# Sums of squares over partitions in a delta rule: one float32 product against two fp32r products of an upper and a lower part

## The edit

The squares are split as the weights are. ScalarE copies them to an fp32r upper part (into KBR and KDR, or KBR, which lie over buffers not in use then), VectorE subtracts that to get the lower part (SQL, or DIR), and TensorE adds two fp32r products with ones, upper and lower, into the same bank. TensorE now waits for VectorE's signals `sql` and `ool`, where it waited for ScalarE's `sq` and `oo`. The matrix of ones moves to the front of the table, and VectorE copies it once in place as fp32r. Some offsets grow by two elements.

```diff
             def delta_net(l):                       # TensorE
                 yield from rest(21 + 8)
-                sq = sc(0, 3072)
-                w.wait_ge(*to("dn_a", l, "sq"))
+                w.wait_ge(*to("dn_v", l, "sql"))
                 for k in range(6):
                     b = side(("dn", l, "ss", k), ("dn_a", l, "ln", k))
-                    mm(b, ones, sq[:, 512 * k:512 * k + 512]).then_inc(*up("dn_p", l, "ss", k))
+                    mm(b, ONER[:, :], (KBR, KDR)[k // 3][:, 512 * (k % 3):512 * (k % 3) + 512], stop=False)
+                    mm(b, ONER[:, :], SQL[:, 512 * k:512 * k + 512], start=False).then_inc(*up("dn_p", l, "ss", k))
...
                 yield from rest(4)
-                w.wait_ge(*to("dn_a", l, "oo"))
+                w.wait_ge(*to("dn_v", l, "ool"))
                 for k in range(3):
                     b = side(("dn", l, "on", k), ("dn_a", l, "on", k))
-                    mm(b, ones, DI[:, 512 * k:512 * k + 512]).then_inc(*up("dn_p", l, "on", k))
+                    mm(b, ONER[:, :], KBR[:, 512 * k:512 * k + 512], stop=False)
+                    mm(b, ONER[:, :], DIR[:, 512 * k:512 * k + 512], start=False).then_inc(*up("dn_p", l, "on", k))
...
             def delta_net(l):                       # ScalarE
                 yield from rest(21)
-                act(sc(0, 3072), sc(4662, 3072), ACT.Square, "dn_a", l, "sq")
+                act(sc(0, 3072), sc(4662, 3072), ACT.Square)
+                act(KBR[:, :], sc(0, 1536), ACT.Copy, "dn_a", l, "sqh", 0)
+                act(KDR[:, :], sc(1536, 1536), ACT.Copy, "dn_a", l, "sqh", 1, lag=1)
...
                 out_of(1)
-                act(DI, OC, ACT.Square, "dn_a", l, "oo")
+                act(DI, OC, ACT.Square)
+                act(KBR[:, :], DI, ACT.Copy, "dn_a", l, "oo")
                 yield from rest(4)
...
             def delta_net(l):                       # VectorE
-                yield from rest(21 + 8)
+                yield from rest(21 + 1)
+                for k, hi in enumerate((KBR, KDR)):
+                    yield
+                    w.wait_ge(*to("dn_a", l, "sqh", k))
+                    tt(SQL[:, 1536 * k:1536 * k + 1536], sc(1536 * k, 1536), hi[:, :].bitcast(F32), ALU.subtract,
+                       *(("dn_v", l, "sql") if k else ()), lag=k)
+                yield from rest(5)
...
-                yield from rest(9)
+                yield from rest(4)
+                w.wait_ge(*to("dn_a", l, "oo"))
+                tt(DIR[:, :], DI, KBR[:, :].bitcast(F32), ALU.subtract, "dn_v", l, "ool")
+                yield from rest(5)
                 w.wait_ge(*to("dn_a", l, "onr"))
...
             def block1(l):                          # VectorE
+                if not l:
+                    w.wait_ge(*to("head"))
+                    copy(ONER[:, :], tbl("ones"))
                 zero(HB[:, :, 0:30])
```

More of the change, by code:

```diff
@@ L156, in table_order @@
 def table_order():
-    first = ["eps", "norm_w", "ones", "ident", "invf", "b_conv_w", "b_conv_b", "c_conv_w", "c_a_log", "c_dt_bias"]
+    first = ["ones", "norm_w", "eps", "ident", "invf", "b_conv_w", "b_conv_b", "c_conv_w", "c_a_log", "c_dt_bias"]
     return first + [n for n in list(const_columns()) + CHAN + ROW if n not in first]
@@ L257, in program @@
         tb_at = nc.sbuf_base - 4 * NT
+        tab_at = nc.sbuf_base - 4 * NT
         SM = ctx.enter_context(nc.sbuf_tensor("SM", [128, 1056], F32))
@@ L332, in sbank @@
             return PS[:, 2048 + 512 * i:2560 + 512 * i]
-        ident, ones = tbl("ident"), tbl("ones")
-        NH, NM = AT["ones"] + 128, AT["c_dt_bias"] + 12
+        ONER = nc.alloc_sbuf_tensor_at("ONER", [128, 128], F32R, offset=tab_at + 4 * AT["ones"])
+        ident, ones = tbl("ident"), ONER[:, :].bitcast(F32)
+        NH, NM = AT["eps"] + 1, AT["c_dt_bias"] + 12
         DIAG = pair(SM[:, 704:960])
@@ L344, in program @@
         CQ, CK, CV = sc(4662, 1536), sc(4662 + 1536, 1536), sc(4662 + 3072, 1536)
-        o0 = 4662 + 4608
+        o0 = 4664 + 4608
         KB, EG, DS, DI, KD = (sc(o0 + 1536 * k, 1536) for k in range(5))
@@ L350, in program @@
         RV, RW, U2, WT, OC = KB, CV, TT_, XX, DS
-        HB = sc(16950, 1144).rearrange("p (m c) -> p m c", m=4)
-        CFT = sc(16950, 1024)
+        HB = sc(16952, 1144).rearrange("p (m c) -> p m c", m=4)
+        CFT = sc(16952, 1024)
         QK, AV, KR, QT, KT2 = QA[:, 0:2048], QA[:, 2048:2560], sc(2048, 1024), sc(3584, 1536), sc(5120, 1024)
@@ L373, in program @@
               UL1)
+        SQL = over("SQL", 4096, [128, 3072], F32R)
+        KBR = over("KBR", 4096 + o0, [128, 1536], F32R)
+        DIR = over("DIR", 4096 + o0 + 3 * 1536, [128, 1536], F32R)
+        KDR = over("KDR", 4096 + o0 + 4 * 1536, [128, 1536], F32R)
         MIX = QA[:, 0:1024].rearrange("p (j t) -> p j t", j=4)
```

## The computation

```python
def l2_norm(x):
    return x * lax.rsqrt(jnp.sum(x * x, axis=-1, keepdims=True) + EPS)

def gated_deltanet(qkv_raw, b_raw, a_raw, conv_w, a_log, dt_bias):
    ...
    q, k, v = jnp.split(qkv, 3, axis=-1)
    q = l2_norm(q.reshape(bsz, T, C_HEADS, C_HEAD_DIM))
    k = l2_norm(k.reshape(bsz, T, C_HEADS, C_HEAD_DIM))
    ...
    return gated_delta_rule_chunked(q, k, v, g, beta)

def first_block(...):
    for l in range(DEPTH):
        h = rms_norm(x, norm_w[l])
        p = h @ w_in[l]
        ...
        ob = conformer_conv_module(ub, ...) * jax.nn.silu(zb)
        oc = gated_deltanet(qkv_c, b_c, a_c, ...)
        oc = rms_norm(oc, c_onorm_w[l]) * jax.nn.silu(zc...)
        y = jnp.concatenate([oa, ob, oc], axis=-1)
        x = x + y @ w_out[l]
```

## The kernel as it stood

| what | value |
|---|---|
| time, median of 3 | 2366.91 us (2366.69 to 2366.96) |
| the profiled execution's own time | 2367.18 us |
| its span in the trace | 2365.4 us |
| TensorE matmul (PE) busy | 2346.3 us, 99% |
| VectorE (DVE) busy | 1675.6 us, 71% |
| ScalarE (ACT) busy | 1283.1 us, 54% |
| chain of waits that ended last, by engine | PE 97%, DVE 2%, ACT 1% |
| mean granted clock of TensorE | 0.997 |

### One profiled run, no edit

One profiled execution on the slowest core, in us unless ns is written; L12 is line 12 of the kernel. 1 busy time (PEld: TensorE's weight loads), 2 busy tenths in 40 slices (PEclk: granted clock), 3 DMA queues, 4 the chain that ended last, 5 costly groups with the idle time before them and its releaser, 6 DMA issues.

```text
span 2365.4 us, 35787 instructions
## 1 busy us (share of the span) xinstructions
PE 2346.3 (99%) x15332; PEld 2091.4 (88%) x15332; DVE 1675.6 (71%) x1922; ACT 1283.1 (54%) x1434; POOL 0.2 (0%) x4
## 2 busy tenths in 40 slices
PE   9999999999999999999999999999999999999997
PEld 9999898899998988988888888888888888888886
DVE  7888768558986685667567576676668668678774
ACT  6554366545543655444434334475566575667573
POOL 0000000000000000000000000000000000000000
PEclk9999999999999999999999999999999999999999
DMA  7543334555533345555555555565455555555553
GB/s 266 204 179 132 120 143 156 191 217 186 179 125 124 136 170 196 187 192 193 187 190 196 189 185 195 193 221 194 145 196 183 191 196 186 188 196 187 202 204 119
DMA packets 64558, 428.03 MB, mean 181 GB/s; under 512 B 7184, under 2 KB 7824, under 8 KB 15504
## 3 DMA queue, kind: packets, MB, share of 16 engines
q1 hardware_dynamic: 61568, 414.48, 48.7%
q10 hardware_dynamic: 2832, 11.27, 1.3%
HBM read 421.53 MB, written 4.19 MB: 180 GB/s over the span
## 4 chain that ended last, share of the span: by engine, by line
PE 97%; DVE 2%; ACT 1%; issue 0%; DMA 0%; DVEq 0%; ACTq 0%
PE PS L456 95%; PE PS L616 1%; ACT Q L1111 1%; DVE Q L1783 0%; PE PS L914 0%; PE PS L748 0%; DVE X L1787 0%; PE PS L735 0%; DVE Q L1787 0%; PE PS L895 0%; DVE SM L1802 0%; DVE H L1783 0%; DVE E L1783 0%; DMA W<-in_wall 0%; ACT L1111 0%
## 5 line engine op out<-in xcount | busy, mean ns | idle before, releaser
L1818 DVE TENSOR_TENSOR WL<-W,WH 128x2048 fp32r<-128x2048 f32 (+3 forms) x406 | 887.7, 2194 | 453.9 <-ACT WH L1125 453.2
L1125 ACT ACTIVATE WH<-W 128x2048 fp32r<-128x2048 f32 (+3 forms) x406 | 740.9, 1836 | 492.1 <-PE PS L456 430.7
L456 PE MATMUL PS<-H,WH 128*128 128x256 f32 (+1 forms) x4864 | 868.9, 325 | 0.7 <-ACT H L1111 0.7
L456 PEld LDWEIGHTS PS<-H,WH 128*128 128x128 f32 x4864 | 740.7, 191 | 72.5 <-ACT WH L1125 0.8
L456 PE MATMUL PS<-H,WL 128*128 128x256 f32 x3392 | 491.3, 284 | 0.1
L456 PEld LDWEIGHTS PS<-H,WL 128*128 128x128 f32 x3392 | 446.5, 192 | 8.0 <-issue 1.8
L456 PE MATMUL PS<-WH,H 128*128 128x512 f32 (+1 forms) x1280 | 331.2, 379 | 0.0
L456 PEld LDWEIGHTS PS<-WH,H 128*128 128x128 f32 x1280 | 234.1, 188 | 46.0
L456 PE MATMUL PS<-WH,YS 128*128 128x512 f32 x1024 | 273.8, 389 | 0.0
L456 PEld LDWEIGHTS PS<-WH,YS 128*128 128x128 f32 x1024 | 192.2, 188 | 40.0
L456 PE MATMUL PS<-WL,H 128*128 128x512 f32 (+1 forms) x640 | 197.6, 388 | 0.1
(11 more groups left out here) (164 smaller groups left out, 1634.9 us busy)
## 6 DMA issues: line engine op xcount, KB each, us to landing
W<-in_wall SPq DMA_DIRECT2D x374, 1024.0 KB, 4.8
W<-in_wall SPq DMA_DIRECT2D x22, 512.0 KB, 3.5
W<-in_wall SPq DMA_DIRECT2D x8, 536.0 KB, 3.4
X<-in_x ACTq DMA_DIRECT2D x1, 2048.0 KB, 9.5
xsave<-X ACTq DMA_DIRECT2D x1, 2048.0 KB, 8.5
X<-xsave ACTq DMA_DIRECT2D x1, 2048.0 KB, 9.7
Q<-in_g_post ACTq DMA_DIRECT2D x8, 256.0 KB, 3.5
Q<-in_g_ple_out ACTq DMA_DIRECT2D x2, 1024.0 KB, 4.5
```

The costliest lines, as they stand in the source:

```text
L456: return e.matmul(o, l, r, start=start, stop=stop, skip_group_check=True)
L1125: e.activation(WH[:, s % NSPL, 0:m], W[:, c % NRAW, 0:m], ACT.Copy).then_inc(*up("hi", c))
L1818: e.tensor_tensor(WL[:, c % NRAW, 0:m], W[:, c % NRAW, 0:m], WH[:, s % NSPL, 0:m].bitcast(F32), ALU.subtract).then_inc(*up("lo", c))
```

## Forecast, written ahead of the run

TensorE was taken to bound the kernel, busy for 99% of the span; -7.7 (cheaper products) + 2 x 2.9 (conformer's sum) + 2 x 0.1 (q and k) = -1.7 us, so 2365.2 us, between 2359.2 and 2367.8.

## Timing with the edit

The edit hardly moved the run time (+0.15%).

The kernel takes 2370.36 us (median of 20 runs, 2368.38 to 2371.88) against 2366.68 us before (20 runs, 2365.70 to 2367.98), a ratio of 1.0015 with a 95% interval of 1.0008 to 1.0021. It is 3.7 us slower; 2365.2 us, between 2359.2 and 2367.8, had been predicted.

A forecast was written before the change was run, and what follows sets the result against it.

The forecast's parts named there:

- where the gain goes: At the output, VectorE stands for ScalarE's copy, the conformer's sum comes late, and TensorE waits 2.9 us in each layer.
- q and k: Ahead of q's and k's sums, two subtractions end about when TensorE arrives, at a wait of 0.1 us a layer.
- a wait was priced at its own length: TensorE's wait for the conformer's sum at the output, entered in the forecast's sum as 2 x 2.9 us.
- the gain: In the sums with ones, fp32r products replacing eighteen float32 ones take 7.7 us off TensorE's path.
- The price before: The eighteen float32 products with ones, nine a layer, were taken as 36 instructions and 16.1 us busy.
- The price after: The 36 fp32r instructions with ones were to take 0.233 us each, 8.4 us in all.
- the case without the wait: If the conformer's sum slips past without TensorE's wait, the time is 2359.3 us.
- The rival that fell: VectorE's 5.25 us more a layer delay weights' lower parts, TensorE waits about 3 us more a layer: 2371 us; no own chance.

## Afterwards

### Why the prediction was wrong

The measured outcome, 3.7 us slower, has one main cause: at the output of the delta rule VectorE's new subtraction waits for ScalarE's new copy, in a turn ahead of the last step and the sum of another branch, the conformer, and so TensorE, which takes that sum next, stands 2.90 us for it in each of two layers; behind that standstill it runs for some microseconds at half clock (1.2 GHz). Waits and half clock cost about 6.1 and 3.5 us, against a gain of 6.1 us from the cheaper products. With all of the change kept and only this order turned round, the kernel took 2360.90 us, 6.4 us less than before the change, where the change took 3.7 us more.

**Right: where the gain goes.** The prediction said that VectorE would stand for ScalarE's copy, that the conformer's sum would come late by that, and that TensorE would wait 2.9 us in each layer. The trace after shows VectorE standing 6.00 us there and TensorE standing 2.90 us, twice. Across that wait TensorE's work falls 3.06 us further behind the trace before, 6.1 us in two layers. This came from writing down, turn by turn, which engine's generator runs first, with the durations of the trace before.

**Right: q and k.** The subtractions ahead of the sums of q and k were to end about when TensorE arrives. Right ahead of these products TensorE loses 0.12 us in the first layer (0.1 had been said); it starts them 0.47 us later than in the trace before, but 0.35 us of that stand there already some 30 us from the program's start, and no run isolates them. With only these sums split the kernel took 2362.83 us, 4.5 us less than the kernel before beside it, where twice the 1.87 us by which the trace after is ahead behind these sums make 3.7 us.

**The step that failed: a wait was priced at its own length.** The forecast's sum took 2.9 us a layer for the wait and nothing for what follows it. After the wait the granted clock was 0.50, that is 1.2 GHz, for some 6 us in the first layer and 3 to 4 us in the second. The stretch from the conformer's sum to the next group's first product took 7.54 and 6.28 us, where it took 4.68 us after an equal wait behind which the clock held (first layer of the kernel with only the output's sum split): 2.9 and 1.6 us more. That profiled execution was the slowest of the 20. For the typical one the cost comes from the kernel in which TensorE made idle products during the same wait: it took 0.2 us more than before the change instead of 3.7, so the half clock costs 3.5 us (2.8 us if the times of the two kernels are subtracted as they stand). No term of the sum was there for it.

The trace before the change held the warning. TensorE's one wait of that size, 4.03 us ahead of a float32 transpose at 1666.96, is followed by a granted clock of 0.50, in stretches of the kernel before (us, busy time of PE, PEld, DVE, ACT and POOL with counts, granted clock, DMA share, GB/s), and there eight transposes took 1.97 us where later ones take 1.03:

```profile
1664.00:1666.00 2.00, 0.00 (x0) 0.00 (x0) 1.90 (x5) 1.46 (x3) 0.00 (x0) 1.00 0.81 291
1666.00:1668.00 2.00, 1.04 (x5) 1.04 (x6) 1.89 (x4) 0.00 (x0) 0.00 (x0) 0.58 0.49 205
1668.00:1670.00 2.00, 1.98 (x10) 1.58 (x9) 1.48 (x4) 1.37 (x4) 0.00 (x0) 0.50 0.00 0
1670.00:1672.00 2.00, 2.00 (x12) 2.00 (x10) 1.94 (x5) 1.69 (x5) 0.00 (x0) 0.50 0.00 0
```

The mean clock of 0.997 hides such a stretch; the clock behind each wait shows it.

The Trainium skill, page "TensorE: Matmul & The Clock Gate", Part 1 (the HAM clock gate), says that the clock has two levels, that it is granted by how busy TensorE has lately been, and that the point where it rises differs between runs of one kernel. This case's traces agree on the two levels, with 1.00 and 0.50. That the fall comes and goes, too, is shown by four waits of 2.90 us, two in the profile of the change and two in that of the kernel with only the output's sum split: they cost between nothing and 2.9 us of clock.

**A term mis-sized: the gain.** 7.7 us were expected of the cheaper products. Where neither that wait nor the slow clock follows, all of the change gives 6.4 us (2360.90 against 2367.32 us). The price before was too high: the group's busy time, 16.1 us for 36 instructions, or 0.447 us each, counts the tail in the pipeline where the next instruction follows late. ScalarE's logarithms, each released by one product of two instructions, start 0.86 us apart in the trace before (181.35, 182.21, 183.07), so 0.43 us an instruction, and that is 0.6 us less for all 36. The price after was right: in the trace after, the fp32r products for q and k start 0.23 us apart (0.233 had been said).

Across the sums of q and k the trace after gains 2.14 us in the first layer, the 0.12 us of waiting taken off. Of that, 1.86 us are left where the conformer's sum is reached (1.87 in the second layer). Some 0.27 us are lost at a group of twelve transposes behind them, which takes 1.73 us (from 233.56) where it took 1.47 us (from 235.36): ahead of its last four the weight load stands 0.18 us for VectorE. TensorE comes to this group 1.80 us earlier than before, VectorE, whose work runs back to back there, starts the operations that read PSUM only 1.21 us earlier (233.30 against 234.51). The same wait stands in the second layer, and in the profile of every kernel that splits the sums of q and k; where only the output's sum is split, the group takes 1.47 us. So here TensorE meets VectorE, at 0.5 us in two layers; whether by VectorE's added work or because TensorE came earlier, no run separates. With 1.20 us a layer at the output (from the conformer's sum to the next group 4.58 us without a wait, 5.78 us before), 6.1 us remain.

**Put together,** from these parts: -6.1 (products) + 6.1 (waits) + 3.5 (clock) = +3.5 us, against the 3.7 us measured and the -1.7 us predicted. The term of the clock was itself taken from these times, so the sum tests the other two alone: they come to nothing, and the kernel with TensorE kept busy in the wait took 0.2 us more than before the change. The forecast's figure for the case without the wait is 0.1 us off by its own terms (2366.9 - 7.7 + 0.2 = 2359.4 us, not 2359.3).

**The rival that fell.** The prediction's way to a slower kernel was that VectorE's longer work delays the lower parts of the weights by about 3 us a layer. The time did end on that side, but not by that: the kernel with all of that work and another order is the fastest of those measured, and in no trace does a product stand for those lower parts (weight loads stand 1.0 us for them in the trace after, 0.8 us before). What TensorE does lose to VectorE in this way is the 0.27 us a layer at the transposes.

### What to carry to other kernels

A wait of a saturated TensorE is priced at its length and at what the clock does behind it: look in the trace at hand for the granted clock after each of its waits, stretch by stretch. Where two engines' programs are interleaved by turns, a new dependency placed in a turn holds up everything behind it in that engine's order, other branches included; here it had to go one place back, behind a sum that was needed sooner, and about 10 us hung on it. Price an instruction by the distance of starts in the timeline, not by its group's busy time, where it runs in short bursts: here, in the kernel with the order turned round, the four groups of split products show 4.9 + 4.8 + 2.4 + 2.4 = 14.5 us busy, only 1.6 us less than the 16.1 us of the products that they replaced, while starts 0.43 us apart had become starts 0.23 us apart and the kernel had become 6.4 us faster.

### What the runs showed of the hardware

The same standstill of 2.90 us does not always lower the clock. In one execution with only the output's sum split, it left the clock at 1.00 in the first layer and at 0.50 in the second; in the profiled execution of the change, both fell, for stretches of unequal length. The 20 runs of the change spread accordingly: six with a mean granted clock of 0.996 took 2368.38 to 2369.54 us, nine at 0.995 took 2369.90 to 2371.03 us, and five at 0.994 took 2371.40 to 2371.88 us. What decides whether it falls, no run here isolates.
